# Attention scores as split products in three passes, and a new order of the work that feeds them

## The chip, the cores and the metric

One core of one Trainium2 chip runs the kernel. The metric is device microseconds of that core for one execution.

## The reference, cut to what matters

Two layers over 512 positions and 1024 features. Each layer projects the normed rows once, mixes them in two ways (a gated spatial mixer and differential attention), and adds a SwiGLU block behind that. The change touches the attention and the projections that feed it.

```python
for l in range(DEPTH):
    h = rms_norm(x, pre_mix_g[l])
    z = jnp.einsum('bsd,de->bse', h, w_in[l])     # u | v | q | k | value columns, 512 of each
    uv = gelu(z[..., o_u:o_q])
    y_a = gmlp_mixer(u, v_g, ...)
    y_b = diff_attention(z[..., o_q:o_k], z[..., o_k:o_val], z[..., o_val:], ...)
    x = x + rms_norm(concat(y_a, y_b) @ w_out[l], post_mix_g[l])
    ...                                           # SwiGLU

def diff_attention(q, k, v, ...):                 # 4 heads, 2 maps of 64 features in each
    q = apply_rope(q, cos, sin) * (DIFF_QK_DIM ** -0.5)
    k = apply_rope(k, cos, sin)
    def block(i):                                 # 128 queries
        s = jnp.einsum('bqhjd,bkhjd->jbhqk', qb, k)
        s = jnp.where(mask, s, NEG_INF)           # chunks of 64, causal
        p = jax.nn.softmax(s, axis=-1)
        a = p[0] - lam * p[1]
        return jnp.einsum('bhqk,bkhe->bqhe', a, v)
```

## The kernel before

Five engines run five programs written out by hand, with semaphores between them: TensorE (PE), ScalarE (ACT), VectorE (DVE), GpSimd (POOL) and SyncE (SP), which issues nearly all of the DMAs. Each engine takes its instructions in the order in which they are written, and one that waits holds all behind it on that engine.

**Products.** A large product is taken apart: each factor is kept as a high part (`fp32r`) and a low part, the rest, and `product` (L584 to L586) makes three passes, high by high, high by low and low by high, into one PSUM bank. ACT makes the high parts of the weights (`high`, L1029), POOL their low parts (`low`, L515). SP loads the weights in chunks of two halves, ahead of time.

**Queries and keys.** The tiles of `QK_TILES` alternate: keys and queries of head 0 (tiles 0 and 1), of head 1 (2 and 3), head 2 (4 and 5), head 3 (6 and 7). `qk_half(l, n, lower)` and `upper` are two times 12 passes of 512 columns for tile n, into banks 4, 5, 6, 7, 0, 1, 0, 1. When TensorE has ended a tile, ACT copies it to `swap` with its quarters exchanged (`swapped(n)`, four copies, L1162), and DVE rotates it (`rotate(n)`: a cosine product in the bank, L1511 or L1513, a sine product in `swap`, L1514, and the sum into `k_rot` or `q_rot`, L1517).

**Attention.** `scores(l, n)` works on 128 queries of one head: n = 4 x head + i, against (i + 1) x 128 keys. Its two matmuls (L645) are the two maps, on rows 0 to 63 and 64 to 127 of the array, in fp32, into two banks; there are two pairs of banks, so block n waits for `a_ready` of block n - 2. DVE masks and takes the maxima (`maxima(n)`, L1523 and L1525), ACT the exponentials (`exponentials(n)`, L1174), and DVE joins the two maps (`combine(n)`, L1532 to L1539), which raises `a_ready`. TensorE then turns the weights (`turn(n)`, L660), after it has waited for `a_ready` of that block; ACT copies them back (`copy_turned(n)`, L1182), and `weigh(m)` (L675) multiplies two blocks with the values. `take_heads(m)` (L1191) brings the result to SBUF.

**Around it.** The value rows (`va`), the spatial gate (`gate`, L689, with `add_terms`, L1557, on DVE) and the u columns (`u_half`, in banks 0 and 1) stand between these steps on TensorE. The gated rows are taken apart into `ya_hi` (ACT, `gated_high`) and `ya_lo` (POOL).

The order on TensorE from tile 4 on, in both kernels: qk4 lower, scores 6, turn 5, weigh 1, qk4 upper, scores 7, gate 0, qk5 lower, turn 6, weigh 2, qk5 upper, turn 7, qk6 lower, gate 1, qk6 upper, scores 8, gate 2, weigh 3, qk7 lower, scores 9, gate 3, qk7 upper, u0 lower, turn 8, scores 10, u0 upper, turn 9, scores 11, u1 lower. `qk_half(6)` and `(7)` wait until tiles 4 and 5 have left banks 0 and 1, `u_half(0)` and `(1)` the same for tiles 6 and 7. `turn(9)` also waits for `copy_turned(8)`.

Of the kernel before, what the change touches and what calls it, by code (L numbers as in the profile page):

```python
# [8 lines left out]
F32 = mybir.dt.float32  # L9
F32R = mybir.dt.float32r  # L10
BF16 = mybir.dt.bfloat16
ALU = mybir.AluOpType
# [3 lines left out]
P = 128  # L16
# [4 lines left out]
def trunk(nc, x, pre_mix_g, w_in, gmlp_ln_g, gmlp_ln_b, gmlp_ws, gmlp_b, lambda_q1, lambda_k1, lambda_q2,  # L21
# [5 lines left out]
    ST = S // P  # L27
# [45 lines left out]
    with ctx:  # L73
        def sb(name, shape, dt=F32, stack=ctx):
            return stack.enter_context(nc.sbuf_tensor(name, shape, dt))

        def sem(name):
            return ctx.enter_context(nc.semaphore(name))
# [12 lines left out]
        with ExitStack() as mixers:  # L91
            v_gate = sb("v_gate", [P, ST, G * P], stack=mixers)
            v_att = sb("v_att", [P, ST, H * P], stack=mixers)
            swap = sb("swap", [P, 2, S], stack=mixers)
            scratch = sb("scratch", [P, 2, D], stack=mixers)
            attnT = sb("attnT", [P, 2048], stack=mixers)
            k_rot = sb("k_rot", [P, H, S], stack=mixers)
            uT = sb("uT", [P, G, S], stack=mixers)
            o_rows = sb("o_rows", [P, ST, H * P], stack=mixers)
            ws = sb("ws", [P, G, P], stack=mixers)  # L100
            trig = sb("trig", [P, 2, S], stack=mixers)
            ya_hi = sb("ya_hi", [P, G, S], F32R, mixers)
            wsT = sb("wsT", [P, G, P], stack=mixers)
            g_bias = sb("g_bias", [P, G, P], stack=mixers)
            add_t = sb("add_t", [P, G, P], stack=mixers)
            q_rot = sb("q_rot", [P, H, S], stack=mixers)
            ya_lo = sb("ya_lo", [P, G, S], F32R, mixers)
        hid_hi = sb("hid_hi", [P, FT, S], F32R)
        hid_lo = sb("hid_lo", [P, FT, S], F32R)
# [27 lines left out]
        root_x = sb("root_x", [P, ST])  # L137
        rs_x = sb("rs_x", [P, ST])


        xn = scratch
        prob = [scratch[:, 0, b * S:(b + 1) * S] for b in range(2)]
# [87 lines left out]
        qk_cos = sem("qk_cos")  # L230
        qk_sin = sem("qk_sin")
        qk_rotated = sem("qk_rotated")
        ws_turned = sem("ws_turned")
        ws_copied = sem("ws_copied")
        ws_masked = sem("ws_masked")
# [344 lines left out]
        def _(pe):  # L580
# [52 lines left out]
            def scores(l, n):  # L633
                h, i = divmod(n, ST)
                w = (i + 1) * P
                if i == 0:
                    pe.wait_ge(qk_rotated, 8 * l + 2 * h + 2)
                if n == 0:
                    pe.wait_ge(vg_gelu, ST * l + 4)
                elif n > 1:  # L640

                    pe.wait_ge(a_ready, NS * l + n - 1)
                for j in range(2):
                    ps = slice(j * HD, (j + 1) * HD)
                    last = mm(bank[SC_BANKS[n % 2][j]][:, 0:w], q_rot[ps, h, i * P:(i + 1) * P], k_rot[ps, h, 0:w],  # L645
                              start=True, stop=True)
                last.then_inc(sc_ready, 1)

            def turn(l, n):
                pe.wait_ge(a_ready, NS * l + n + 1)  # L650
                if n == 0:
                    pe.wait_ge(qk_rotated, 8 * l + 3)
                elif n == 6:
                    pe.wait_ge(gm_added, G * l + 1)
                elif n == 8:
                    pe.wait_ge(gm_added, G * l + 4)
                else:
                    pe.wait_ge(at_copied, NS * l + n)
                for k in range(n % ST + 1):
                    last = tr(b_tr[T_BANK][:, k, :], attn[n % 2][:, k * P:(k + 1) * P], ident[:, :])  # L660
                last.then_inc(at_ready, 1)
# [37 lines left out]
            def qk_half(l, n, ks):  # L699

                c, h = (C_QK if n < 4 else C_QK2) + n // 2 % 2, n % 2
                if ks[0] == 0:
                    if n == 3 and l == 0:
                        pe.wait_ge(par_ready, 1)
                    elif n == 4 or n == 5:
                        pe.wait_ge(va_copied, ST * l + n - 1)
                    elif n > 5:
                        pe.wait_ge(qk_rotated, 8 * l + n - 1)
                last = tall_part(l, c, h, QK_BANKS[n], ks)
                if ks[-1] == KT - 1:  # L710
                    last.then_inc(w_done, 1)

            def u_half(l, t, ks):
                if ks[0] == 0:
                    if t < 2:
                        pe.wait_ge(qk_rotated, 8 * l + 7 + t)
                    else:
                        pe.wait_ge(u_copied, G * l + t - 1)
                last = tall_part(l, C_U + t // 2, t % 2, t % 2, ks)
                if ks[-1] == KT - 1:  # L720
                    last.then_inc(w_done, 1)
# [111 lines left out]
            for l in range(L):  # L833
# [40 lines left out]
                def va(c, h, rows):  # L874
                    value_rows(l, c, C_VA, rows, [0, 1, 0, 1], att_row_ready, va_done, (h,))


                qk_half(l, 2, lower)
                qk_half(l, 2, upper)
                scores(l, 0)  # L880
                qk_half(l, 3, lower)
                scores(l, 1)
                qk_half(l, 3, upper)
                scores(l, 2)
                turn(l, 0)
                va(C_VA, 0, (0, 1))
                va(C_VA, 1, (0, 1))
                scores(l, 3)
                turn(l, 1)
# [1 line left out]
                va(C_VA + 1, 1, (0, 1))  # L891
                scores(l, 4)

                pe.wait_ge(qk_rotated, 8 * l + 4)
                pe.wait_ge(tables_landed, 16 * 3 * (l + 1))
                for g in range(G):
                    last = tr(b_tr[O_BANK][:, g, :], ws[:, g, :], ident[:, :])
# [114 lines left out]
        def _(act):  # L1012
# [122 lines left out]
            for l in range(L):  # L1135
# [17 lines left out]
                def swapped(n):  # L1153
# [9 lines left out]
                                  ACT.Copy, scale=SCALE if QK_TILES[n][0] == Q0 else 1.0)  # L1163
                    last.then_inc(qk_swapped, 1)

                def exponentials(n):
                    w = (n % ST + 1) * P
                    act.wait_ge(max_ready, NS * l + n + 1)
                    if n >= 2:
                        act.wait_ge(a_ready, NS * l + n - 1)  # L1170
                    for j in range(2):
                        o = bank[SC_BANKS[n % 2][j]][:, 0:w]

                        fn(prob[n % 2][:, 0:w] if j == 0 else o, o, ACT.Exp, bias=nmx[:, n, j:j + 1],  # L1174
                           accum_out=psumr[:, n, j:j + 1]).then_inc(exp_done, 1)
# [31 lines left out]

                def gated_high(g):
                    act.wait_ge(ya_mul, G * l + g + 1)
                    fn(ya_hi[:, g, :], uT[:, g, :], ACT.Copy).then_inc(ya_hi_ready, 1)  # L1210

                def head_high(h):
# [16 lines left out]
                    fn(lam_exp[:, :, :], lam_sum[:, :, :], ACT.Exp).then_inc(lam_exp_ready, 1)  # L1229
                high(l, 4, 0)  # L1230
                swapped(1)
                high(l, 4, 1)
                swapped(2)
                exponentials(0)
                high(l, 5, 0)
                exponentials(1)
                copy_turned(0)
                high(l, 5, 1)
                exponentials(2)
                swapped(3)  # L1240
                copy_turned(1)
                exponentials(3)
                copy_values(0)
# [19 lines left out]
                exponentials(7)  # L1263
                high(l, 8, 0)
                copy_turned(6)
                take_heads(2)
                high(l, 8, 1)
                copy_turned(7)
                swapped(5)
                take_heads(3)  # L1270
                swapped(6)
                exponentials(8)
                high(l, 9, 0)
                exponentials(9)
                swapped(7)
                high(l, 9, 1)
                copy_turned(8)
                exponentials(10)
                copy_turned(9)
# [125 lines left out]
        def _(dve):  # L1405
# [96 lines left out]
            for l in range(L):  # L1502
                def rotate(n):
                    col, h = QK_TILES[n]
                    dst = (k_rot if col == K0 else q_rot)[:, h, :]
                    o = bank[QK_BANKS[n]]
                    dve.wait_ge(qk_swapped, 8 * l + n + 1)
                    if n == 0:
# [5 lines left out]
                    tt(swap[:, n % 2, :], swap[:, n % 2, :], trig[:, 1, :], ALU.mult).then_inc(qk_sin, 1)  # L1514
                    dve.wait_ge(qk_cos, 8 * l + n + 1)
                    dve.wait_ge(qk_sin, 8 * l + n + 1)
                    tt(dst, o[:, :], swap[:, n % 2, :], ALU.add).then_inc(qk_rotated, 1)  # L1517

                def maxima(n):
                    b, w = SC_BANKS[n % 2][0], (n % ST + 1) * P  # L1520
# [64 lines left out]
                        .then_inc(par_ready, 1)  # L1585
                rotate(0)
                rotate(1)
                if l == 0:
                    dve.wait_ge(lam_exp_ready, 1)
                    tt(lam_d[:, :], lam_exp[:, 1, :], lam_exp[:, 0, :], ALU.subtract).then_inc(lam_steps, 1)  # L1590
# [4 lines left out]
                        ts(par[:, m, SUBLN:SUBLN + 1], par[:, m, SUBLN:SUBLN + 1], 1.0 - LAM_INIT[m], None, ALU.mult)\  # L1595
                            .then_inc(par_ready, 1)
                    dve.wait_ge(par_ready, 1 + 2 * L)
                maxima(0)
                dve.wait_ge(ln_root_ready, l + 1)
                nc.vector.reciprocal(ln_rs[:, :], ln_root[:, :]).then_inc(ln_rs_ready, 1)  # L1600
                dve.wait_ge(ln_rs_ready, l + 1)
                normalize_gate(0)
                normalize_gate(1)
                rotate(2)
                combine(0)
                maxima(1)
                maxima(2)
                combine(1)
                combine(2)
                normalize_gate(2)  # L1610
                normalize_gate(3)
                rotate(3)
                maxima(3)
                combine(3)
                maxima(4)
# [8 lines left out]
                maxima(7)  # L1624
                add_terms(0)
                rotate(4)
                combine(7)
                rotate(5)
                add_terms(1)
                maxima(8)  # L1630
                add_terms(2)
                rotate(6)
                maxima(9)
                add_terms(3)
                combine(8)
                combine(9)
                rotate(7)
                maxima(10)
                combine(10)
                maxima(11)  # L1640
                combine(11)
# [198 lines left out]
```

## Time and profile before

| | us |
|---|---|
| median of 3 runs | 1102.12 (1101.6 to 1102.2) |
| the profiled execution | 1101.89 |
| its span | 1100.0 |
| TensorE matmuls busy | 1089.4 (99%) |
| DVE, ACT, POOL busy | 589.6, 581.5, 572.4 |
| attention of layer 0, of layer 1 (about) | 56 to 165, 596 to 706 |

The span is what the profiler saw of the program; 1.9 us lie outside it. Matmuls are pipelined, and a recorded matmul ends after the next has begun, so that the distance between two starts tells what one costs in a row, not its recorded length. In a timeline a row gives start, length, engine, line, operation and tiles, with a count where equal instructions are merged, and in square brackets the idle time ahead of it and what ended it.

### The profile page before, as it was taken

What the parts mean: (1) busy time and instruction counts of PE and PEld (TensorE: products, weight loads), DVE (VectorE), ACT (ScalarE), POOL (GpSimd) and SP (SyncE); (2) the same over time, 40 slices, a digit from 0 to 9 for tenths busy, and PEclk for the clock granted to TensorE, in tenths of its full rate; (3) what the DMA queues carried; (4) which work ended last, traced back from release to release, by engine and by line L of the source; (5) the groups of instructions that cost most, each with busy time, mean ns of one, the idle gap of its engine ahead of it and who ended that gap; (6) DMA issues with size and microseconds to landing.
All of it is one profiled execution on the core that took longest, in us unless ns stands there. A gap on an engine that the chain in (4) does not pass through costs nothing.

```text
span 1100.0 us, 17465 instructions
## 1 busy us (share of the span) xinstructions
PE 1089.4 (99%) x6770; PEld 964.3 (88%) x6770; DVE 589.6 (54%) x1013; ACT 581.5 (53%) x1153; POOL 572.4 (52%) x448
## 2 busy tenths in 40 slices
PE   8999999999999999999999999999999999999998
PEld 7777778999999999888887787789999999998886
DVE  5363535788888886000254445548887888830103
ACT  6656684566555554122356557846555555531212
POOL 3434345657666665544434323645766666655440
PEclk8999999999999999999999999999999999999999
DMA  8323113414343333632244221134343433353212
GB/s 278 116 77 89 65 58 96 154 39 126 106 116 112 89 108 135 215 101 95 77 128 131 77 77 58 59 97 133 93 117 99 116 109 91 110 210 115 96 58 77
DMA packets 144791, 118.33 MB, mean 108 GB/s; under 512 B 3754, under 2 KB 120004, under 8 KB 144708
## 3 DMA queue, kind: packets, MB, share of 16 engines
q1 hardware_dynamic: 144692, 117.20, 34.1%
q8 instruction: 54, 0.88, 0.3%
q14 instruction: 29, 0.24, 0.1%
q10 hardware_dynamic: 16, 0.00, 0.0%
HBM read 110.90 MB, written 6.29 MB: 107 GB/s over the span
## 4 chain that ended last, share of the span: by engine, by line
PE 97%; ACT 1%; DVE 1%; issue 0%; DMA 0%; POOL 0%; DVEq 0%
PE banks L584 30%; PE banks L586 30%; PE banks L585 30%; PE banks L645 2%; PE banks L675 2%; PE banks L593 1%; PE banks L660 1%; PE banks L689 1%; DMA x_rows<-in_x_dram 0%; PE banks L696 0%; ACT swap L1162 0%; ACT xg_hi L1050 0%; POOL w_lo L515 0%; DVE xg_lo L1432 0%; PE banks L904 0%
## 5 line engine op out<-in xcount | busy, mean ns | idle before, releaser
L515 POOL TENSOR_TENSOR w_lo<-raw,w_hi 128x512 fp32r<-128x512 f32 x202 | 258.0, 1301 | 307.0 <-ACT w_hi L1029 307.0
L533 POOL TENSOR_TENSOR w_lo<-raw,w_hi 128x512 fp32r<-128x512 f32 x200 | 260.6, 1314 | 142.2 <-ACT w_hi L1098 138.0
L584 PE MATMUL banks<-xg_hi,w_hi 128*128 128x256 f32 (+1 forms) x896 | 278.1, 310 | 0.2
L586 PE MATMUL banks<-xg_lo,w_hi 128*128 128x256 f32 (+1 forms) x896 | 274.4, 306 | 0.0
L585 PE MATMUL banks<-xg_hi,w_lo 128*128 128x256 f32 (+1 forms) x896 | 274.0, 306 | 0.0
L1029 ACT ACTIVATE w_hi<-raw 128x1024 fp32r<-128x1024 f32 x102 | 106.9, 1057 | 170.5 <-PE banks L586 156.0
L1098 ACT ACTIVATE w_hi<-raw 128x512 fp32r<-128x512 f32 x200 | 124.8, 630 | 111.9 <-DVE raw L1706 60.3
L584 PEld LDWEIGHTS banks<-xg_hi,w_hi 128*128 128x128 f32 x896 | 171.2, 191 | 10.9 <-issue 3.3
L586 PEld LDWEIGHTS banks<-xg_lo,w_hi 128*128 128x128 f32 x896 | 171.2, 191 | 8.2
L585 PEld LDWEIGHTS banks<-xg_hi,w_lo 128*128 128x128 f32 x896 | 171.3, 191 | 6.5
L584 PE MATMUL banks<-w_hi,hid_hi 128*128 128x512 f32 x352 | 137.2, 390 | 0.0
L586 PE MATMUL banks<-w_lo,hid_hi 128*128 128x512 f32 x352 | 137.0, 389 | 0.0
L585 PE MATMUL banks<-w_hi,hid_lo 128*128 128x512 f32 x352 | 137.0, 389 | 0.0
L584 PE MATMUL banks<-s_part,w_hi 128*128 128x256 f32 x480 | 135.8, 283 | 0.0
L585 PE MATMUL banks<-s_part,w_lo 128*128 128x256 f32 x480 | 135.8, 283 | 0.0
L586 PE MATMUL banks<-s_part,w_hi 128*128 128x256 f32 x480 | 135.8, 283 | 0.0
L584 PEld LDWEIGHTS banks<-s_part,w_hi 128*128 128x128 f32 x480 | 92.2, 192 | 0.0
L585 PEld LDWEIGHTS banks<-s_part,w_lo 128*128 128x128 f32 x480 | 92.2, 192 | 0.0
L586 PEld LDWEIGHTS banks<-s_part,w_hi 128*128 128x128 f32 x480 | 92.2, 192 | 0.0
L1712 DVE TENSOR_TENSOR w_lo<-banks,w_hi 128x512 fp32r<-128x512 f32 x80 | 54.9, 686 | 53.7 <-ACT w_hi L1098 53.7
L1452 DVE TENSOR_TENSOR banks<-banks,gpost 128x512 f32<-128x512 f32 x16 | 10.6, 696 | 126.6 <-ACT junk L1063 126.6
L586 PEld LDWEIGHTS banks<-w_lo,hid_hi 128*128 128x128 f32 x352 | 66.1, 188 | 13.9
(166 smaller groups left out, 1857.8 us busy)
## 6 DMA issues: line engine op xcount, KB each, us to landing
raw<-in_w_gate_up_dram SPq DMA_DIRECT2D x88, 512.0 KB, 4.0
raw<-in_w_down_dram SPq DMA_DIRECT2D x44, 512.0 KB, 3.5
raw<-in_w_in_dram SPq DMA_DIRECT2D x40, 512.0 KB, 3.7
raw<-in_w_out_dram SPq DMA_DIRECT2D x16, 512.0 KB, 3.5
x_spill<-x_rows SPq DMA_DIRECT2D x8, 512.0 KB, 4.9
x_rows<-x_spill SPq DMA_DIRECT2D x8, 512.0 KB, 4.7
x_rows<-in_x_dram SPq DMA_DIRECT2D x4, 512.0 KB, 7.2
out_dram<-x_rows SPq DMA_DIRECT2D x8, 256.0 KB, 2.1
```

What stands on the lines that cost most here:

```text
L515: last = tt(lo[:, piece], raw_half(l, c, h)[:, piece], hi[:, piece].bitcast(F32), ALU.subtract)
L533: tt(lo, full, hi.bitcast(F32), ALU.subtract).then_inc(w_ready, 1)
L584: mm(o, stat[0], mov[0], start=first, stop=False)
L585: mm(o, stat[1], mov[0], start=False, stop=False)
L586: return mm(o, stat[0], mov[1], start=False, stop=last)
L593: last = tr(b_tr[4 * half + r][:, k, :], xn[:, r % 2, at:at + P], ident[:, :])
L645: last = mm(bank[SC_BANKS[n % 2][j]][:, 0:w], q_rot[ps, h, i * P:(i + 1) * P], k_rot[ps, h, 0:w], start=True, stop=True)
L660: last = tr(b_tr[T_BANK][:, k, :], attn[n % 2][:, k * P:(k + 1) * P], ident[:, :])
L675: last = mm(bank[O_BANK][:, (n % 2) * P:(n % 2 + 1) * P], attn_t(n, k), v_att[:, k, h * P:(h + 1) * P], start=(k == 0), stop=(k == i))
L1029: fn(high_low(l, c, h)[0], raw_half(l, c, h), ACT.Copy).then_inc(w_hi_ready, 1)
L1098: fn(factor(l, f, i)[0], full, ACT.Copy).then_inc(w_hi_ready, 1)
L1712: tt(lo, t_place(l, f, i), hi.bitcast(F32), ALU.subtract).then_inc(t_ready, 1)
```

## The change

The scores become split products: the rotated keys and queries are kept as high and low parts, and each map takes three `fp32r` passes in place of one fp32 matmul, at no fewer than 256 columns. The low parts lie in `ya_hi` and `ya_lo`, so `gated_high` waits until the last scores of its head are through. For each of the eight tiles the rotation's sum stays in the bank, ACT copies its high part out (`rotated_high`), and DVE writes the low part (`rotated_low`), which raises `qk_ready`; all that waited for `qk_rotated` on TensorE waits for `qk_ready`. The orders on TensorE (early part), ACT and DVE change as follows: tiles 3 and 5 are swapped, rotated and taken apart sooner, and the first maxima come after two gate rows.

```diff
-            k_rot = sb("k_rot", [P, H, S], stack=mixers)
+            k_rot = sb("k_rot", [P, H, S], F32R, mixers)
-            q_rot = sb("q_rot", [P, H, S], stack=mixers)
+            q_rot = sb("q_rot", [P, H, S], F32R, mixers)
+        k_low, q_low = ya_hi, ya_lo
...
             def scores(l, n):
                 h, i = divmod(n, ST)
                 w = (i + 1) * P
                 if i == 0:
-                    pe.wait_ge(qk_rotated, 8 * l + 2 * h + 2)
+                    pe.wait_ge(qk_ready, 8 * l + 2 * h + 2)
...
-                for j in range(2):
-                    ps = slice(j * HD, (j + 1) * HD)
-                    last = mm(bank[SC_BANKS[n % 2][j]][:, 0:w], q_rot[ps, h, i * P:(i + 1) * P], k_rot[ps, h, 0:w],
-                              start=True, stop=True)
+                w = max(w, 2 * P)
+                for n_pass, (q, k) in enumerate(((q_rot, k_rot), (q_low, k_rot), (q_rot, k_low))):
+                    for j in range(2):
+                        ps = slice(j * HD, (j + 1) * HD)
+                        last = mm(bank[SC_BANKS[n % 2][j]][:, 0:w], q[ps, h, i * P:(i + 1) * P], k[ps, h, 0:w],
+                                  start=(n_pass == 0), stop=(n_pass == 2))
                 last.then_inc(sc_ready, 1)
...
                 qk_half(l, 2, lower)
                 qk_half(l, 2, upper)
+                qk_half(l, 3, lower)
                 scores(l, 0)
-                qk_half(l, 3, lower)
+                qk_half(l, 3, upper)
                 scores(l, 1)
-                qk_half(l, 3, upper)
+                va(C_VA, 0, (0, 1))
                 scores(l, 2)
                 turn(l, 0)
-                va(C_VA, 0, (0, 1))
                 va(C_VA, 1, (0, 1))
                 scores(l, 3)
...
+                def rotated_high(n):
+                    act.wait_ge(qk_rotated, 8 * l + n + 1)
+                    col, h = QK_TILES[n]
+                    fn((k_rot if col == K0 else q_rot)[:, h, :], bank[QK_BANKS[n]][:, :], ACT.Copy)\
+                        .then_inc(qk_hi_ready, 1)
...
                 def gated_high(g):
                     act.wait_ge(ya_mul, G * l + g + 1)
+                    act.wait_ge(sc_ready, NS * l + ST * g + ST)
...
                 swapped(1)
+                rotated_high(0)
                 high(l, 4, 1)
+                rotated_high(1)
                 swapped(2)
                 exponentials(0)
                 high(l, 5, 0)
+                rotated_high(2)
+                swapped(3)
                 exponentials(1)
                 copy_turned(0)
                 high(l, 5, 1)
                 exponentials(2)
-                swapped(3)
+                rotated_high(3)
                 copy_turned(1)
...
                 copy_turned(6)
+                swapped(5)
+                rotated_high(4)
                 take_heads(2)
                 high(l, 8, 1)
+                rotated_high(5)
                 copy_turned(7)
-                swapped(5)
                 take_heads(3)
                 swapped(6)
                 exponentials(8)
+                rotated_high(6)
                 high(l, 9, 0)
                 exponentials(9)
                 swapped(7)
                 high(l, 9, 1)
+                rotated_high(7)
                 copy_turned(8)
...
-                    tt(dst, o[:, :], swap[:, n % 2, :], ALU.add).then_inc(qk_rotated, 1)
+                    tt(o[:, :], o[:, :], swap[:, n % 2, :], ALU.add).then_inc(qk_rotated, 1)
+
+                def rotated_low(n):
+                    dve.wait_ge(qk_hi_ready, 8 * l + n + 1)
+                    col, h = QK_TILES[n]
+                    hi, lo = (k_rot, k_low) if col == K0 else (q_rot, q_low)
+                    tt(lo[:, h, :], bank[QK_BANKS[n]][:, :], hi[:, h, :].bitcast(F32), ALU.subtract)\
+                        .then_inc(qk_ready, 1)
...
                 rotate(0)
                 rotate(1)
+                rotated_low(0)
+                rotated_low(1)
...
-                maxima(0)
...
                 normalize_gate(0)
                 normalize_gate(1)
+                maxima(0)
                 rotate(2)
                 combine(0)
+                rotated_low(2)
                 maxima(1)
                 maxima(2)
                 combine(1)
+                rotate(3)
                 combine(2)
+                rotated_low(3)
                 normalize_gate(2)
                 normalize_gate(3)
-                rotate(3)
                 maxima(3)
...
                 maxima(7)
                 add_terms(0)
                 rotate(4)
+                rotate(5)
+                rotated_low(4)
                 combine(7)
-                rotate(5)
+                rotated_low(5)
                 add_terms(1)
                 maxima(8)
                 add_terms(2)
                 rotate(6)
+                rotated_low(6)
                 maxima(9)
                 add_terms(3)
                 combine(8)
                 combine(9)
                 rotate(7)
                 maxima(10)
+                rotated_low(7)
                 combine(10)
```

## Rows read from the trace of the kernel before

**Rows 1.** The page, parts 1 and 2: busy time, and granted clock in 40 slices.

```profile
PE 1089.4 (99%) x6770; PEld 964.3 (88%) x6770; DVE 589.6 (54%) x1013; ACT 581.5 (53%) x1153; POOL 572.4 (52%) x448
...
PEclk8999999999999999999999999999999999999999
```

**Rows 2.** TensorE's waits: engine, line, releaser; us in total, times, longest.

```profile
PE banks L645 <- DVE q_rot L1517: 0.2, 1, 0.2
```

**Rows 3.** Timeline of TensorE: scores blocks of 128 and 512 columns, and their neighbours.

```profile
76.38 0.49 PE L645 MATMUL banks<-k_rot,q_rot 64*128 64x128 f32 x4
76.80 0.66 PE L897 MATMUL banks<-ident,ws 128*128 128x128 f32 x4
...
99.58 0.39 PE L586 MATMUL banks<-xg_lo,w_hi 128*128 128x512 f32 x1
99.90 1.13 PE L645 MATMUL banks<-k_rot,q_rot 64*128 64x512 f32 x4
100.96 0.49 PE L689 MATMUL banks<-wsT,v_gate 128*128 128x128 f32 x2
```

**Rows 4.** Timeline of TensorE: two passes of 256 columns in the feed-forward block.

```profile
400.28 0.28 PE L584 MATMUL banks<-xg_hi,w_hi 128*128 128x256 f32 x1
400.40 0.28 PE L585 MATMUL banks<-xg_hi,w_lo 128*128 128x256 f32 x1
```

**Rows 5.** Timeline of TensorE: the last pass of tile 5, and turn(7).

```profile
108.25 0.40 PE L586 MATMUL banks<-xg_lo,w_hi 128*128 128x512 f32 x1
108.48 0.60 PE L660 MATMUL banks<-ident,scratch 128*128 128x128 f32 x4
```

**Rows 6.** Groups by line: tiles of 512 columns copied from PSUM, and their low parts.

```profile
L1098 ACT ACTIVATE w_hi<-banks 128x512 fp32r<-128x512 f32 x80 | 47.8, 597 | 25.1 <-DVE banks L1694 23.1 <-PE banks L586 0.7
...
L1712 DVE TENSOR_TENSOR w_lo<-banks,w_hi 128x512 fp32r<-128x512 f32 x80 | 54.9, 686 | 53.7 <-ACT w_hi L1098 53.7
```

**Rows 7.** Timeline of ACT: the swap of tile 4.

```profile
100.01 2.39 ACT L1162 ACTIVATE swap<-banks 32x512 f32<-32x512 f32 x4 [0.30 <-PE banks L586]
```

**Rows 8.** Timeline of DVE: the rotation of tile 4 (first and last step), and combine(7).

```profile
103.13 0.69 DVE L1511 TENSOR_TENSOR banks<-banks,trig 128x512 f32<-128x512 f32 x1
...
104.52 0.69 DVE L1517 TENSOR_TENSOR k_rot<-banks,swap 128x512 f32<-128x512 f32 x1
105.13 0.16 DVE L1532 RECIPROCAL rinv<-psumr 128x2 f32<-128x2 f32 x1
...
105.63 0.75 DVE L1539 SCALAR_TENSOR_TENSOR scratch<-banks,cw,scratch 128x512 f32<-128x512 f32 x1
```

**Rows 9.** Timeline of TensorE: scores(0) of layer 0.

```profile
55.94 0.49 PE L645 MATMUL banks<-k_rot,q_rot 64*128 64x128 f32 x4 [0.22 <-DVE q_rot L1517]
```

**Rows 10.** Windows: PE, PEld, DVE, ACT, POOL busy (count); granted clock; DMA share, GB/s.

```profile
10.00:14.00 4.00, 4.00 (x13) 3.31 (x14) 2.60 (x8) 2.23 (x5) 1.82 (x1) 0.50 0.99 353
14.00:18.00 4.00, 4.00 (x16) 3.32 (x15) 2.16 (x8) 4.00 (x11) 1.01 (x1) 0.75 0.80 229
```

**Rows 11.** Timeline of TensorE: products that begin again at the start of layer 0.

```profile
9.97 0.79 PE L584 MATMUL banks<-w_hi,xg_hi 128*128 128x512 f32 x1 [2.01 <-DVE xg_lo L1432]
...
14.26 0.78 PE L584 MATMUL banks<-w_hi,xg_hi 128*128 128x512 f32 x1
```

**Rows 12.** Timeline of ACT: the swaps of tiles 6 and 7, and copy_turned(8).

```profile
119.94 2.39 ACT L1162 ACTIVATE swap<-banks 32x512 f32<-32x512 f32 x4
...
126.44 2.39 ACT L1162 ACTIVATE swap<-banks 32x512 f32<-32x512 f32 x4
...
129.94 0.28 ACT L1182 ACTIVATE attnT<-banks 128x128 f32<-128x128 f32 x1
```

**Rows 13.** Timeline of TensorE: first pass of u_half(0), and turn(9).

```profile
125.62 0.39 PE L584 MATMUL banks<-xg_hi,w_hi 128*128 128x512 f32 x1
...
132.28 0.38 PE L660 MATMUL banks<-ident,scratch 128*128 128x128 f32 x2
```

**Rows 14.** Instructions of line 645: weight loads, ns min/median/max, first and last start, form.

```profile
L645 PEld LDWEIGHTS banks<-k_rot,q_rot x128: 182/184/186, 55.9 to 693.7; 64*128 64x128 f32 x128
```

More of the change, by code:

```diff
@@ L232, in trunk @@
         qk_rotated = sem("qk_rotated")
+        qk_hi_ready = sem("qk_hi_ready")
+        qk_ready = sem("qk_ready")
         ws_turned = sem("ws_turned")
@@ L651, in turn @@
                 if n == 0:
-                    pe.wait_ge(qk_rotated, 8 * l + 3)
+                    pe.wait_ge(qk_ready, 8 * l + 3)
                 elif n == 6:
@@ L707, in qk_half @@
                     elif n > 5:
-                        pe.wait_ge(qk_rotated, 8 * l + n - 1)
+                        pe.wait_ge(qk_ready, 8 * l + n - 1)
                 last = tall_part(l, c, h, QK_BANKS[n], ks)
@@ L715, in u_half @@
                     if t < 2:
-                        pe.wait_ge(qk_rotated, 8 * l + 7 + t)
+                        pe.wait_ge(qk_ready, 8 * l + 7 + t)
                     else:
@@ L892, in _ @@
                 scores(l, 4)
-                pe.wait_ge(qk_rotated, 8 * l + 4)
+                pe.wait_ge(qk_ready, 8 * l + 4)
                 pe.wait_ge(tables_landed, 16 * 3 * (l + 1))
@@ L1504, in rotate @@
                     col, h = QK_TILES[n]
-                    dst = (k_rot if col == K0 else q_rot)[:, h, :]
                     o = bank[QK_BANKS[n]]
```

## The prediction

> **What bounds the kernel now.** I read the page first: TensorE's matmuls are busy 1089.4 of 1100.0 us, and its granted clock stands at full level in every slice but the first [rows 1]. Then its waits: in the stretch the change touches, both layers together, TensorE waits once, 0.2 us, for the rotated queries at scores(0) of layer 0 [rows 2]; the other four rows of that view belong to the kernel's start. So there is no slack on TensorE to win back: what the edits take out of its stream or add to it goes into the time in full, and so does each microsecond for which it must stand at a wait. An operation added to ScalarE (ACT) or VectorE (DVE) costs nothing by its duration, and everything by what it makes TensorE wait for. The two layers run through this stretch alike; I work in layer 0's times and double. The sum is made against the profiled execution, 1101.9 us (span 1100.0 and 1.9 around it), 0.2 under the median of 1102.1.
>
> **The scores themselves.** One scores block is now two fp32 matmuls on 64 rows, recorded as four. A 128-column block takes 0.42 us from its start to the next instruction, a 512-column block 1.06 [rows 3]: 0.21 us fixed and 0.213 more for each 128 columns, with the widths between on that line. 0.213 us is 4 x 128 columns at 2.4 GHz: I read it as four passes, the two 64-row halves of the array side by side (two passes, one half after the other, would have the same slope; that reading goes to rival (b)). The new block has three fp32r passes, the narrowest at 256 columns. No row shows an fp32r matmul on 64 rows; the nearest are those on 128 rows, which start 0.12 us apart at 256 columns [rows 4] and 0.23 at 512 (108.25 to 108.48 [rows 5]), so 0.175 at 384. With the same fixed 0.21 (the last pass counts without its 0.013 of spacing) the blocks become 0.56, 0.56, 0.72 and 0.88 us against 0.42, 0.635, 0.85 and 1.06: +0.14, -0.07, -0.13 and -0.18, together about -0.2 for a head, and -1.6 for eight heads. Bounds: pure streaming, with no spacing, gives -2.9. At the other end, were each pass to wait for its weights, two more loads of under 0.2 us a block would make it several us slower (a rival below).
>
> **The early part: tiles 0 to 3.** Each tile gains a copy on ACT (rotated_high) and a subtraction on DVE (rotated_low). Same work in other places: 0.60 us from PSUM on ACT, 0.69 on DVE [rows 6]. A swap is 2.39 us on ACT [rows 7], a rotation 2.08 on DVE (103.13 to 105.21 [rows 8]). TensorE came to scores(0) at 55.7 and waited until 55.94, the end of the rotation of tile 1 [rows 9]. Now it does the lower half of tile 3 first (12 passes of 0.23, 2.7 us) and arrives at about 58.4, while the rotation is followed by 0.6 and 0.7: ready at 57.3. The 0.2 us wait goes. The next places I estimate in the same way, from these durations in the written order of each queue. Next come scores(2) and turn(0), which want combine(0) and tile 2 taken apart: both are done near 63.5, and TensorE arrives at 65.3 or later, with a quarter of the values product now ahead of it. Scores(3) wants combine(1), which follows maxima(2) on DVE: 68.3 against 69.0, the closest place. The values' copies, behind the later maxima(3), clear bank 0 some 0.3 us before TensorE wants it. So nothing here but -0.2 us once; if one of these covers fails, it costs a few tenths.
>
> **The middle part: tiles 4 and 5.** Here TensorE's order is unchanged and the other two engines' is not. TensorE ends tile 5 with the pass that starts at 108.25 us and goes straight to turn(7), the four transposes at 108.48 [rows 5]. These wait for a_ready of combine(7). On DVE combine(7) now runs at 105.13 to 106.38, right behind rotate(4), 2.1 us before it is wanted [rows 8]. In the changed order rotate(5) and rotated_low(4) stand **ahead of** combine(7). rotate(5) wants swapped(5), and swapped(5) wants the last pass of tile 5, the instruction just before turn(7) on TensorE. So a chain starts when TensorE arrives, and TensorE waits for all of it. From the pass at 108.25: +0.43 to the start of the swap (tile 4's last pass starts at 99.58, its swap at 100.01 [rows 3, 7]), +2.39 for the four copies, +0.03 and 2.08 for rotate(5), +0.61 for rotated_low(4) (0.69 less the 0.08 by which DVE's instructions overlap; its copy on ACT is done beside rotate(5)), +1.17 for combine(7) (1.25 less 0.08) [rows 6 to 8]. That is 6.7 us after 108.25, thus about 115.0, where turn(7) started at 108.48: **6.5 us of wait, 13.0 in two layers**. Nothing covers it, as TensorE is the bound before and after. What queues behind it: on DVE rotated_low(5) and add_terms(1), on ACT take_heads(2), high(8,1) and rotated_high(5), which the stopped swap now holds up; all of these are done, or have their slack again, by the time TensorE comes back. SP's and POOL's orders are untouched; the one weight tile that comes later, high(8,1), is wanted by u_half(1), some 25 us on.
>
> **The clock after that wait.** A wait of this length with TensorE idle is not in this trace. The nearest is at the start: the granted clock stood at the half level, 1.2 of 2.4 GHz, from 10 to 16 us (0.50, then 0.75 as the mean over 14 to 18 [rows 10]), after 2.0 us idle. It was full again 6.0 us after the products resumed at 9.97, and 1.7 after those at 14.26 began [rows 11]. Half a level for so long owes 3.0 or 0.9 us; a clock that stays up owes nothing. After the new wait TensorE goes on densely but from a long standstill, so I take the middle of the two, 2.0 us a layer, 4.0 in all. The Trainium skill (TensorE: Matmul & The Clock Gate, Part 1) says that the throttled level is the default and activity is what releases it; by that rule an idle wait this long costs clock as well, which no row here shows for a wait in mid-kernel.
>
> **The late part: tiles 6 and 7.** The splits come on top of a chain that had little slack. swapped(6) starts at 119.94 [rows 12]; with scores(8) longer by 0.14 I shift it to 120.1; then swap 2.39, rotate 2.08, copy 0.60, subtraction 0.69 and some 0.1 of handing over: tile 6 is ready at 125.95. u_half(0), which takes its bank, would start at 125.7 (125.62 [rows 13], and the changed blocks): 0.25 us of wait. The same two operations push maxima(9), exponentials(9) and swapped(7) (126.44 in the row) back by 1.4 us, and rotated_high(7), which wants the end of rotate(7), now stands before copy_turned(8) on ACT. Swap ends at 130.2, rotate(7) at 132.3, the copies 0.6 and 0.28 [rows 6, 12]: 133.2, where it was 130.2. turn(9), which wants it, arrives at about 132.5 (132.28 [rows 13] and 0.2): 0.75 us. Together 1.0 us a layer, 2.0 in all, bounds 0 and 3. The gated rows' new wait for sc_ready costs nothing: they run after later scores have been taken.
>
> **The sum.** +13.0 (turn(7)) + 4.0 (clock) + 2.0 (late part) - 1.6 (scores) - 0.2 (start) = +17.2 us, 1101.9 + 17.2 = 1119.1 us. I say 1119.
>
> **Rivals.** (a) The clock keeps its full level through the wait: 4.0 us less, 1115. For it: no fall is seen after the first 16 us; against it: no long idle stretch is seen there either. (b) A pass on 64 rows cannot load its weights under the one before. The Trainium skill (TensorE: Matmul & The Clock Gate, Part 3) states that a weight load overlaps with running matmuls only where the row group differs; by its loading time, 128 columns at 1.2 GHz, an estimate of 0.107 us a load, the sum would be 1126. On this kernel's rows, passes of 256 columns on one row group follow each other in 0.12 us [rows 4], which leaves no room for a load; the loads of the scores blocks are recorded with 0.18 us each [rows 14]. As a mechanism here: passes two and three of 32 blocks each start a load later, 64 x 0.18 = +11.8 us, 1131. Were the two halves to run one after the other, six passes with the same spacing would give 0.93, 0.93, 1.25 and 1.57 us a block, +13.7 in place of -1.6, 1134. (c) On the other side: DVE does not stand at rotate(5), and combine(7) goes ahead of it. It decides at one point: if combine(7) has ended by 108.5 us, turn(7) does not wait. Then the wait, its clock and most of the late part, which rests on the same order, are gone, and -1.8 is left: 1100. Against it: in the trace DVE runs every operation of this stretch in the written order, and combine(7) itself began only when rotate(4) had ended [rows 8].
>
> **How the numbers follow.** Forecast, near 1119 (its own range 1116 to 1122: clock 0.9 to 3.0 a layer, scores down to -2.9): 0.78. (a) 0.12. (b) 0.06. (c) 0.04. Leaving (c) and the upper end of (b) out, the range is 1114 to 1123: from (a) with pure streaming, to the forecast with the long clock loss, the late part at its upper bound and half a us of failed cover in each early part. This kernel's times can tell 0.2% from no change; only (c) comes near or below that: faster 0.03, same 0.01, slower 0.96.
>
> **What would show it.** TensorE's waits after should have one new row of about 6.5 us, twice, from the attention weights to the transposes of turn(7); DVE idle before rotate(5)'s cosine product, released by the swap, and combine(7) after it; a granted clock near 0.5 for some microseconds behind each wait; scores blocks of 0.56, 0.56, 0.72 and 0.88 us; waits of a few tenths at u_half(0) and turn(9). The forecast is wrong if TensorE does not stand at turn(7), or if the blocks run at other than three passes' time.

## The result, and the profile after

The changed kernel takes 1119.22 us (median of 4 runs, 1118.47 to 1120.05) against 1101.89 for the kernel before (median of 4): a ratio of 1.0159, 95% interval 1.0146 to 1.0172. The forecast was 1119, with a range of 1114 to 1123. The profiled execution took 1120.05 us with a span of 1118.3, 18.3 more than the span of before.

TensorE's waits in the kernel after (engine, line, releaser; us in total, times, longest), which answer to [rows 2]:

```profile
PE banks L667 <- DVE scratch L1568: 12.7, 2, 6.4
...
PE banks L667 <- ACT attnT L1195: 1.2, 2, 0.6
...
PE banks L588 <- DVE ya_hi L1545: 0.3, 2, 0.2
```

These are rows of idle time. The first is turn(7) behind combine(7), once in each layer; the second turn(9) behind copy_turned(8); the third u_half(0) behind tile 6's low part. The row for the rotated queries at scores(0) is gone. The timeline of TensorE at turn(7), which answers to [rows 5]:

```profile
107.68 0.39 PE L590 MATMUL banks<-xg_lo,w_hi 128*128 128x512 f32 x1
114.43 1.11 PE L667 MATMUL banks<-ident,scratch 128*128 128x128 f32 x4 [6.37 <-DVE scratch L1568]
115.20 0.77 PE L588 MATMUL banks<-xg_hi,w_hi 128*128 128x512 f32 x1
115.77 0.63 PE L589 MATMUL banks<-xg_hi,w_lo 128*128 128x512 f32 x1
116.19 0.63 PE L590 MATMUL banks<-xg_lo,w_hi 128*128 128x512 f32 x1
```

The last pass of tile 5 starts at 107.68 and turn(7) 6.75 us later, where it was 0.23 before: 6.52 us lost. The row of idle time says 6.37, as it counts from the recorded end of that pass. Behind the wait the passes stand 0.43 us apart, not 0.23. What TensorE waited for is in the timelines of ACT and of DVE, which answer to [rows 7, 8]:

```profile
108.10 2.39 ACT L1169 ACTIVATE swap<-banks 32x512 f32<-32x512 f32 x4 [2.94 <-PE banks L590]
110.52 0.60 ACT L1176 ACTIVATE k_rot<-banks 128x512 fp32r<-128x512 f32 x1
```

```profile
103.93 0.70 DVE L1539 TENSOR_TENSOR banks<-banks,swap 128x512 f32<-128x512 f32 x1
110.53 0.70 DVE L1535 SCALAR_TENSOR_TENSOR banks<-banks,trig 128x512 f32<-128x512 f32 x1 [5.90 <-ACT swap L1169]
111.13 0.68 DVE L1536 TENSOR_TENSOR swap<-swap,trig 128x512 f32<-128x512 f32 x1
111.92 0.70 DVE L1539 TENSOR_TENSOR banks<-banks,swap 128x512 f32<-128x512 f32 x1
112.53 0.68 DVE L1545 TENSOR_TENSOR ya_hi<-banks,k_rot 128x512 fp32r<-128x512 f32 x1
113.12 0.15 DVE L1561 RECIPROCAL rinv<-psumr 128x2 f32<-128x2 f32 x1
...
113.62 0.75 DVE L1568 SCALAR_TENSOR_TENSOR scratch<-banks,cw,scratch 128x512 f32<-128x512 f32 x1
```

DVE ends rotate(4) at 104.6 and stands for 5.9 us at rotate(5), with the 1.25 us of combine(7) ready to run behind it. The swap that releases it starts 0.42 us after TensorE's last pass of tile 5. Then swap, rotation, low part and combine(7) run one after the other until 114.4. The granted clock around it (windows of TensorE: busy time and count, granted clock, DMA share, GB/s), which answers to [rows 10]:

```profile
110.00:112.00 2.00, 0.00 (x0) 1.00 0.01 4
112.00:114.00 2.00, 0.00 (x0) 0.66 0.00 0
114.00:116.00 2.00, 1.57 (x6) 0.50 0.00 0
116.00:118.00 2.00, 2.00 (x6) 0.50 0.44 122
118.00:120.00 2.00, 2.00 (x7) 0.64 0.36 140
120.00:122.00 2.00, 2.00 (x14) 1.00 0.00 0
```

The clock falls while TensorE stands. A mean of 0.64 over 118 to 120 means half level for 1.44 of these 2 us, so it comes back at 119.4, 5.0 us after turn(7) began: 2.5 us owed in layer 0. In layer 1 the same happens: the half level lasts from about 662 to 669 (0.54 over 662 to 664, 0.75 over 668 to 670), and turn(7) begins at 663.7, so 2.6 us are owed.

The scores blocks, in the timeline of TensorE, answer to [rows 3]:

```profile
76.04 0.39 PE L652 MATMUL banks<-k_rot,q_rot 64*128 64x256 f32 x2
76.26 0.28 PE L652 MATMUL banks<-k_rot,ya_lo 64*128 64x256 f32 x2
76.38 0.28 PE L652 MATMUL banks<-ya_hi,q_rot 64*128 64x256 f32 x2
76.58 0.65 PE L904 MATMUL banks<-ident,ws 128*128 128x128 f32 x4
...
99.48 0.50 PE L652 MATMUL banks<-k_rot,q_rot 64*128 64x512 f32 x2
99.81 0.40 PE L652 MATMUL banks<-k_rot,ya_lo 64*128 64x512 f32 x2
100.05 0.39 PE L652 MATMUL banks<-ya_hi,q_rot 64*128 64x512 f32 x2
100.37 0.82 PE L696 MATMUL banks<-wsT,v_gate 128*128 128x128 f32 x5
```

Each row is a pair, the two halves of the array. The second and third pass start 0.12 us apart at 256 columns and 0.24 at 512, and a block takes 0.54 to 0.55 and 0.89 us in place of 0.42 and 1.06. Over all 32 blocks of the two traces that is 21.7 us against 23.7, 2.0 saved. The wait at turn(9), in TensorE's timeline:

```profile
140.78 0.39 PE L590 MATMUL banks<-xg_lo,w_hi 128*128 128x512 f32 x1
141.74 0.41 PE L667 MATMUL banks<-ident,scratch 128*128 128x128 f32 x2 [0.57 <-ACT attnT L1195]
```

From start to start that is 0.96 us, where it was 0.24 (132.04 to 132.28): 0.72 lost, 0.57 of it in the row.

### The profile page after: what moved, and what is told of

It reads as the page before. It is cut to its first block, busy times and chain, and to the rows that moved or that the text cites. A ratio compares the mean times of both kernels' runs of the same rounds, so it can differ in the third digit from the quotient of the medians.

```text
span 1118.3 us, 17633 instructions
## 1 busy us (share of the span) xinstructions
PE 1093.9 (98%) x6834; PEld 971.9 (87%) x6834; DVE 600.9 (54%) x1029; ACT 589.7 (53%) x1169; POOL 572.7 (51%) x448
## 4 chain that ended last, share of the span: by engine, by line
PE 94%; ACT 2%; DVE 2%; issue 1%; DMA 0%; POOL 0%; DVEq 0%; ACTq 0%
PE banks L588 29%; PE banks L590 29%; PE banks L589 29%; PE banks L652 2%; PE banks L682 2%; ACT swap L1169 1%; PE banks L597 1%; PE banks L667 1%; PE banks L696 1%; DVE banks L1539 0%; ACT xg_hi L1057 0%; DMA x_rows<-in_x_dram 0%; PE banks L703 0%; DVE swap L1536 0%; DVE banks L1535 0%
## 5 line engine op out<-in xcount | busy, mean ns | idle before, releaser
L588 PEld LDWEIGHTS banks<-w_hi,hid_hi 128*128 128x128 f32 x352 | 66.1, 188 | 13.9 <-POOL w_lo L519 0.3
```

Source lines behind the costliest of these rows:

```text
L588: mm(o, stat[0], mov[0], start=first, stop=False)
```

## The experiments

The theory: the order of tile 5's steps makes TensorE wait, the half clock stretches part of what follows, the late part adds a microsecond a layer, and the scores themselves save two. The main rival: the sixteen copies and subtractions that the split adds cost the time. In each experiment the kernel before ran beside it on the same chip (medians 1101.3 and 1101.6 us).

**The order without the split.** In the kernel before:

```diff
                 rotate(4)
-                combine(7)
                 rotate(5)
+                combine(7)
...
                 copy_turned(6)
+                swapped(5)
                 take_heads(2)
                 high(l, 8, 1)
                 copy_turned(7)
-                swapped(5)
```

> The kernel before, fp32 scores and no split, with the changed order of tile 5 alone: rotate(5) ahead of combine(7) on VectorE, swapped(5) ahead of take_heads(2) on ScalarE. If the order is what costs: turn(7) waits for swap, rotation and combine(7), 5.9 us in each layer (6.5 less the low part), and the half clock behind it owes about 2.5 more: 1118 to 1119. If the split operations are what costs: no change, 1102.

Measured 1117.93 us, ratio 1.0152 (1.0137 to 1.0167). Its waits and TensorE's timeline:

```profile
PE banks L660 <- DVE scratch L1539: 11.5, 2, 5.8
```

```profile
108.67 0.39 PE L586 MATMUL banks<-xg_lo,w_hi 128*128 128x512 f32 x1
114.81 1.11 PE L660 MATMUL banks<-ident,scratch 128*128 128x128 f32 x4 [5.76 <-DVE scratch L1539]
```

Without one instruction of the split, the two moved steps alone bring 16.6 us. The wait is shorter than in the changed kernel by the 0.6 us of rotated_low(4). The clock did not cost the same in both layers: the half level lasts until 120.4 in layer 0, 5.6 us after turn(7) began, but only until 666.5 in layer 1 (0.87 over 666 to 668), 3.1 us after turn(7) began at 663.38. That is 2.8 and 1.6 us, not 2.5 each as expected. The half level had begun 1.2 us ahead of turn(7) in layer 0 and 3.7 in layer 1, and what falls within the wait costs nothing. The time is just under the 1118 to 1119 that were expected.

**The order put right in the middle part.** In the kernel after:

```diff
                 rotate(4)
-                rotate(5)
-                rotated_low(4)
                 combine(7)
+                rotated_low(4)
+                rotate(5)
                 rotated_low(5)
...
                 copy_turned(6)
-                swapped(5)
                 rotated_high(4)
                 take_heads(2)
-                high(l, 8, 1)
-                rotated_high(5)
+                swapped(5)
                 copy_turned(7)
+                high(l, 8, 1)
+                rotated_high(5)
```

> The changed kernel with combine(7) ahead of rotate(5), rotated_low(4) between them, and swapped(5) and copy_turned(7) in places on ScalarE where neither holds up the other. If the order is what costs: the 6.4 us at turn(7) and the half clock go in both layers, the late waits (1.2 at turn(9), 0.3 at u_half) and the shorter scores (-2.0) stay: 1101 to 1102. If the split itself costs: above 1110.

Measured 1102.29 us (1101.0 to 1102.59), ratio 1.0009 (1.0000 to 1.0018), 0.3 above the upper end of what was expected. The wait at turn(7) is gone: of line 667 TensorE's waits have only the row of turn(9) left.

```profile
PE banks L667 <- ACT attnT L1195: 1.2, 2, 0.6
```

The clock stays at full level from 13 us on. All of the split's operations are still there, so the rival falls.

**The clock without the wait.** In the kernel after TensorE makes 26 passes, whose result is overwritten, while it would stand:

```diff
                 qk_half(l, 5, upper)
+                pe.wait_ge(at_copied, NS * l + 7)
+                for n in range(26):
+                    mm(bank[T_BANK][:, :], xg_hi[:, n % KT, 0:P], xg_hi[:, n % KT, :], start=True, stop=True)
                 turn(l, 7)
```

> The changed kernel; TensorE makes 26 passes of 512 columns into a bank that turn(7) overwrites, 5.9 us, while it would stand before turn(7). The wait's end stays where it was. If the half clock behind the wait costs 2.5 us in each layer: granted clock full there, and 1114 to 1115. If the clock costs nothing: 1119.

Measured 1114.07 us, ratio 1.0119 (1.0104 to 1.0134), 5.1 under the changed kernel. Its timeline and its clock (windows as above):

```profile
113.84 0.66 PE L667 MATMUL banks<-ident,scratch 128*128 128x128 f32 x4 [0.47 <-DVE scratch L1571]
114.26 0.47 PE L588 MATMUL banks<-xg_hi,w_hi 128*128 128x512 f32 x1
114.57 0.39 PE L589 MATMUL banks<-xg_hi,w_lo 128*128 128x512 f32 x1
```

```profile
110.00:114.00 4.00, 3.53 (x16) 1.00 0.00 0
114.00:118.00 4.00, 4.00 (x25) 1.00 0.33 116
```

turn(7) still starts when combine(7) lets it: 6.75 us after tile 5's last pass (107.09 here), as in the changed kernel. This execution runs 0.6 us ahead from the kernel's first 20 us on. Behind turn(7) only the clock differs, and by the times that is worth about 2.5 us a layer.

**The late part.** copy_turned(8) ahead of rotated_high(7), in the kernel after:

```diff
                 high(l, 9, 1)
-                rotated_high(7)
                 copy_turned(8)
+                rotated_high(7)
```

> The changed kernel with copy_turned(8) ahead of rotated_high(7) on ScalarE. If that order makes the 0.6 us at turn(9): that wait goes, -1.2 us, 1118; u_half(1) keeps its cover. If turn(9) waits for something else, the wait stays and so does the time, 1119.

Measured 1119.15 us, ratio 1.0162 (1.0145 to 1.0179): no difference that these runs can show, where 1118 was expected. The wait at turn(9) is gone, as expected. But u_half(1) did not keep its cover, as was expected: it now waits in its turn. TensorE's waits and its timeline:

```profile
PE banks L588 <- DVE ya_lo L1545: 0.6, 2, 0.3
```

```profile
141.97 0.40 PE L652 MATMUL banks<-ya_hi,q_rot 64*128 64x512 f32 x2
142.66 0.50 PE L588 MATMUL banks<-xg_hi,w_hi 128*128 128x512 f32 x1 [0.30 <-DVE ya_lo L1545]
```

From start to start these two are 0.69 us apart, in the changed kernel 0.32 (142.65 to 142.97). So of the 0.72 us that turn(9) gives back in a layer, u_half(1) takes 0.37.

The same edit on the kernel with the middle part righted:

> The kernel of e2_middle_righted with copy_turned(8) ahead of rotated_high(7). In e4 that took away 1.2 us of waits at turn(9) and left the time where it was, with a new wait of 0.3 us at u_half(1) in each layer; a wait of 0.2 us at u_half(0) moved the passes behind it by 0.43. If waits before products cost so much more than their row says: 1101.7 to 1102.3, next to nothing gained. If only the row's length counts: 1101.5.

Measured 1101.65 us (1099.9 to 1101.91), 0.6 under that kernel, ratio 0.9999 (0.9990 to 1.0008). The runs of the two overlap, and the two expectations lie too near each other for these times to tell them apart. The starts of the passes in the two traces show a gain of 0.4 us a layer, 0.8 in all. That is what the rows' lengths give (1.2 gone, 0.5 new), so the first expectation, next to nothing gained, missed. Both waits cost more than their rows, and that cancels.

**No new wait left.** As the last, and two further places on ACT. `swapped` now takes the quarters that it copies, so that copy_turned(7) can run between the halves of tile 5's swap:

```diff
-                swapped(5)
+                swapped(5, range(2))
                 copy_turned(7)
-                high(l, 8, 1)
-                rotated_high(5)
+                swapped(5, range(2, 4))
+                rotated_high(5)
+                high(l, 8, 1)
-                take_heads(3)
                 swapped(6)
                 exponentials(8)
+                take_heads(3)
                 rotated_high(6)
```

> The split scores with an order in which no new wait should stand: as e5, with swapped(6) ahead of take_heads(3), and swapped(5) in two halves with copy_turned(7) between. If all of the loss was waits, what is left is the scores' -2.0 and the start's -0.3, with 0.2 to 0.3 for the moved transposes: about 1.9 under the kernel before, 1099.4. If the added operations cost by themselves: 1101 or more.

Measured 1099.26 us (1098.23 to 1099.82, 11 runs), ratio 0.9980 (0.9971 to 0.9988). It beats the kernel before by 2.3 us. TensorE's waits have no row left behind the kernel's first 30 us, and at turn(7), in its timeline, it goes through:

```profile
107.82 0.39 PE L590 MATMUL banks<-xg_lo,w_hi 128*128 128x512 f32 x1
108.06 0.60 PE L667 MATMUL banks<-ident,scratch 128*128 128x128 f32 x4
108.41 0.48 PE L588 MATMUL banks<-xg_hi,w_hi 128*128 128x512 f32 x1
```

**That order with fp32 scores.** One fp32 matmul for each map, on the high parts alone; the kernel leaves out the two products with the low parts, but still makes the splits.

```diff
-                w = max(w, 2 * P)
-                for n_pass, (q, k) in enumerate(((q_rot, k_rot), (q_low, k_rot), (q_rot, k_low))):
-                    for j in range(2):
...
+                for j in range(2):
+                    ps = slice(j * HD, (j + 1) * HD)
+                    last = mm(bank[SC_BANKS[n % 2][j]][:, 0:w], q_rot[ps, h, i * P:(i + 1) * P].bitcast(F32),
+                              k_rot[ps, h, 0:w].bitcast(F32), start=True, stop=True)
```

> The kernel of e6_all_righted with one fp32 matmul for each map, on the high parts alone; the low parts' two products are left out, and the splits are still made. If the three passes save what the blocks show, 1.0 us in each layer: 2.0 above e6. If the gain of e6 comes from the order alone: the same as e6.

Measured 1101.50 us (1100.34 to 1102.01), 2.2 above the last one and equal to the kernel before (ratio 1.0000, 0.9991 to 1.0009). So the gain of the righted kernel is that of the three passes, and the sixteen added operations cost nothing that these runs can show, placed as they are here.

## Why the prediction came out, step by step

- **Where the time goes.** Right: TensorE is the bound, and the loss is waiting time that an order on two other engines made, with the half clock behind it. Rival (c), in which VectorE lets combine(7) pass, is refuted by DVE's 5.90 us of idle time in front of rotate(5).
- **The wait at turn(7).** Forecast 6.5 us a layer from start to start, measured 6.52 (6.4 in the row). Each link of the chain had its duration in a row of before; only their order was new.
- **The clock.** The mechanism was right and the size too small: I took 2.0 us a layer as the middle of 0.9 and 3.0. The windows give 2.5 and 2.6, and filling the wait brings 5.1 for both. Rival (a) falls. The rule of the Trainium skill that I set beside it (TensorE: Matmul & The Clock Gate, Part 1: throttled is the default, activity releases it) agrees with the trace, 0.50 behind the wait and 1.00 with the wait filled.
- **The scores.** Forecast -1.6, measured -2.0 in the blocks and -2.2 between the last two experiments. The blocks of 0.56, 0.72 and 0.88 us came out at about 0.55, 0.72 and 0.89; the rest of the difference is that I rounded the sum of a head, -0.24 from these blocks, to -0.2. Rival (b) falls in both its forms. Passes of one row group start 0.12 us apart, so there the trace differs from the rule of the Trainium skill (TensorE: Matmul & The Clock Gate, Part 3) that a weight load overlaps only where the row group differs; the first pair of a block, with 0.22 us to the second, may show a load that is not covered, which no run here separates.
- **The late part.** Forecast 0.25 us at u_half(0) and 0.75 at turn(9) a layer; from start to start it is 0.43 (last section) and 0.72, where the rows say 0.16 and 0.57. That is 2.3 in both layers against a forecast of 2.0. The prediction put the two waits side by side and did not see that a mended turn(9) hands half of its wait on to u_half(1).
- **The early part.** Right that nothing new waits there and that the 0.2 us at scores(0) goes.

The sum for the profiled executions, from start to start: 13.0 at turn(7), 2.3 in the late part, 0.2 of an old wait gone, 5.1 of clock and -2.0 in the scores make +18.2; the spans differ by 18.3. With the lengths of the rows in place of the starts (12.7, 1.2 and 0.3) it would be only 17.1.

The forecast of 1119 lies nearer to the median of 1119.2 than its sum deserves. The sum said +17.2; the profiled execution shows +18.3, as the clock cost 1.1 more than I took. The four runs spread over 1.6 us with the profiled one the slowest, so the last microsecond of the agreement is luck.

## What to carry to other kernels

Before a step is moved forward on an engine that works in order, ask what it waits for, and whether that comes later than the wish of whatever now stands behind it: here a rotation that wanted TensorE's newest tile was put in front of work that TensorE wanted next, and a chain of 6.5 us was laid bare. An added operation on an engine with slack is free where nothing behind it is wanted soon: in the kernel that gained, ACT stands 2.16 us idle ahead of rotated_high(5), and TensorE does not wait. When a wait is taken away, look at the next waits down the line: the kernel that gained needed four places put right, not one.

## What the runs showed that was not expected

- A long wait of TensorE cost 40% more than its own length: 6.5 us of standing and 2.5 of half clock behind it. Passes that do nothing useful, made during the wait, gave back the second part. Its size is not fixed: behind the waits of 5.8 us in the order without the split it was 2.8 and 1.6 us.
- A wait of TensorE costs more than the idle time in its row. At u_half(0), in TensorE's timeline of the kernel after:

```profile
133.79 0.39 PE L590 MATMUL banks<-xg_lo,w_hi 128*128 128x512 f32 x1
134.34 0.50 PE L588 MATMUL banks<-xg_hi,w_hi 128*128 128x512 f32 x1 [0.16 <-DVE ya_hi L1545]
134.68 0.40 PE L589 MATMUL banks<-xg_hi,w_lo 128*128 128x512 f32 x1
```

From pass to pass it is 0.55 and then 0.34 us where 0.23 each is usual: 0.43 lost, 0.16 of it in the row. The row counts from the recorded end of the pass before, 0.39 us after its start, though the next pass would have started after 0.23; these 0.16 us are missing from the rows of turn(7) and turn(9) as well. The other 0.11 is a longer step from the first pass to the second, the same as behind a scores block (142.97 to 143.31); what makes it is not shown.
